# A hybrid encoder trunk on one core: one expert row in eight weighted by ScalarE and added by GpSimd

## The diff under test

For steps whose number in its block of eight is the last (7, 15, ...), in the first six of the eight tiles (three halves), there is no diagonal and no matmul: 96 of the 1024 steps. ScalarE multiplies the 128 x 1024 v rows in place by their coefficients, and GpSimd adds them in place to the tile of x, one step of the loop later, between two steps' gathers. The waits that counted TensorE's sums count the sums of the two engines by separate semaphores.

```diff
...
 
 RING_U, RING_V, RING_DIAG = 6, 8, 4
 AHEAD, LAG_DIAG, LAG_V = 5, 6, 8
+LAG_SCALE = 7
+
+
+def on_pool(g):
+
+    return g < 6 * TILE and g % 8 == 7
+
+
+POOL_BEFORE = [0]
+for _g in range(GATHERS):
+    POOL_BEFORE.append(POOL_BEFORE[-1] + on_pool(_g))
+
+
+def pool_sums(n):
+
+    return POOL_BEFORE[n]
+
+
+def pe_sums(n):
+    return n - POOL_BEFORE[n]
...
             dve.wait_ge(S.act_done, S.mark("act", ("copied", n)))
             if hd == 0 and t >= 2:
                 yield E.summed(TILE * (t - 1))
-                dve.wait_ge(K.v_free, TILE * (t - 1))
+                dve.wait_ge(K.v_free, pe_sums(TILE * (t - 1)))
+                if pool_sums(TILE * (t - 1)):
+                    dve.wait_ge(K.pool_sum, pool_sums(TILE * (t - 1)))
             idx = K.region("idx", 2, P)[:, t % 2, hd * PK:(hd + 1) * PK].bitcast(u32)
             for i in range(2):
                 src = sc[:, n % 2, i, :]
...
             yield
             g = s - 1
             if 0 <= g < GATHERS:
-                if g >= RING_V:
-                    pool.wait_ge(K.v_free, g - RING_V + 1)
+                if g >= RING_V and on_pool(g - RING_V):
+                    pool.wait_ge(K.pool_sum, pool_sums(g - RING_V + 1))
+                elif g >= RING_V:
+                    pool.wait_ge(K.v_free, pe_sums(g - RING_V + 1))
                 pool.indirect_dma_start(v[:, g % RING_V, :], None, K.dram["peer_v"],
                                         bass.IndirectOffsetOnAxis(idx[:, (g // TILE) % 2, g % TILE:g % TILE + 1], 0)
                                         ).then_inc(K.v_arrived[g % RING_V], 16)
+            g = s - LAG_V
+            if 0 <= g < GATHERS and on_pool(g):
+                pool.wait_ge(K.scaled, pool_sums(g + 1))
+                if pool_sums(g):
+                    pool.wait_ge(K.pool_sum, pool_sums(g))
+                if g >= TILE:
+                    pool.wait_ge(K.x_done, g // TILE)
+                xt = K.region("x", NT, D)[:, (g // TILE) % NT, :]
+                nc.gpsimd.tensor_tensor(xt, xt, v[:, g % RING_V, :], ALU.add).then_inc(K.pool_sum, 1)
             yield
 
     def vector(self):
...
             g = s - LAG_V - 1
             if g >= 0 and g % TILE == TILE - 1:
                 t = g // TILE
-                dve.wait_ge(K.v_free, g + 1)
+                dve.wait_ge(K.v_free, pe_sums(g + 1))
+                if pool_sums(g + 1):
+                    dve.wait_ge(K.pool_sum, pool_sums(g + 1))
                 nc.vector.tensor_tensor(x[:, t % NT, :], x[:, t % NT, :], K.ps[:, 0:2, :].rearrange("p b n -> p (b n)"), ALU.add).then_inc(K.x_done, 1)
                 self.added_n = t + 1
             yield
...
                     dve.wait_ge(K.sig_done, G + 1)
                     dve.wait_ge(K.xg_done, G + 1)
                     if G >= 4:
-                        dve.wait_ge(K.diag_done, 4 * (G - 3))
+                        dve.wait_ge(K.diag_done, pe_sums(4 * (G - 3)))
+                        if pool_sums(4 * (G - 3)):
+                            dve.wait_ge(K.scaled, pool_sums(4 * (G - 3)))
                     nc.vector.tensor_tensor(coef[:, at], xg[:, at], z[:, at], ALU.mult).then_inc(K.coef_done, 1)
             yield
...
         act = nc.scalar
         ident = K.con("ident")
         dots, sq, xg, z, coef = (K.at(AT["dots"] + 16 * i, 16) for i in range(5))
-        diag = K.region("diag", RING_DIAG, P)
+        v, diag = K.region("v", RING_V, D), K.region("diag", RING_DIAG, P)
         one = K.con("one")
         for s in range(-AHEAD, GATHERS + LAG_V + 2):
             if s >= 4 and s < GATHERS + 4:
...
                     act.wait_ge(K.sig_steps, 3 * G + 3)
                     nc.scalar.activation(z[:, at], z[:, at], ACT.Exp, scale=-1.0).then_inc(K.sig_done, 1)
             g = s - LAG_DIAG
-            if 0 <= g < GATHERS:
+            if 0 <= g < GATHERS and not on_pool(g):
                 act.wait_ge(K.coef_done, g // 4 + 1)
-                if g >= RING_DIAG:
-                    act.wait_ge(K.v_free, g - RING_DIAG + 1)
-                nc.scalar.activation(diag[:, g % RING_DIAG, :], ident, ACT.Copy, scale=coef[:, g % 16:g % 16 + 1]).then_inc(K.diag_done, 1)
+                if pe_sums(g) >= RING_DIAG:
+                    act.wait_ge(K.v_free, pe_sums(g) - RING_DIAG + 1)
+                nc.scalar.activation(diag[:, pe_sums(g) % RING_DIAG, :], ident, ACT.Copy, scale=coef[:, g % 16:g % 16 + 1]).then_inc(K.diag_done, 1)
+            g = s - LAG_SCALE
+            if 0 <= g < GATHERS and on_pool(g):
+                act.wait_ge(K.coef_done, g // 4 + 1)
+                act.wait_ge(K.v_arrived[g % RING_V], 16 * (g // RING_V + 1))
+                nc.scalar.activation(v[:, g % RING_V, :], v[:, g % RING_V, :], ACT.Copy, scale=coef[:, g % 16:g % 16 + 1]).then_inc(K.scaled, 1)
             yield
 
     def tensor(self):
...
         v, diag = K.region("v", RING_V, D), K.region("diag", RING_DIAG, P)
         for s in range(-AHEAD, GATHERS + LAG_V + 2):
             g = s - LAG_V
-            go = 0 <= g < GATHERS
+            go = 0 <= g < GATHERS and not on_pool(g)
+            last = TILE - 1
+            while go and on_pool(g // TILE * TILE + last):
+                last -= 1
             if go:
-                pe.wait_ge(K.diag_done, g + 1)
+                pe.wait_ge(K.diag_done, pe_sums(g) + 1)
                 pe.wait_ge(K.v_arrived[g % RING_V], 16 * (g // RING_V + 1))
                 if g % TILE == 0 and g:
                     pe.wait_ge(K.x_done, g // TILE)
-                nc.tensor.matmul(K.ps[:, 0, :], diag[:, g % RING_DIAG, :], v[:, g % RING_V, 0:512], start=(g % TILE == 0), stop=(g % TILE == TILE - 1),
+                nc.tensor.matmul(K.ps[:, 0, :], diag[:, pe_sums(g) % RING_DIAG, :], v[:, g % RING_V, 0:512], start=(g % TILE == 0), stop=(g % TILE == last),
                                  skip_group_check=True)
             yield
             if go:
-                nc.tensor.matmul(K.ps[:, 1, :], diag[:, g % RING_DIAG, :], v[:, g % RING_V, 512:D], start=(g % TILE == 0), stop=(g % TILE == TILE - 1),
+                nc.tensor.matmul(K.ps[:, 1, :], diag[:, pe_sums(g) % RING_DIAG, :], v[:, g % RING_V, 512:D], start=(g % TILE == 0), stop=(g % TILE == last),
                                  skip_group_check=True).then_inc(K.v_free, 1)
+            if 0 <= g < GATHERS:
                 self.summed_n = g + 1
             self.at = s + 1
             yield
```

More of the change, by code:

```diff
@@ L1928, in place @@
                 yield E.summed(TILE * (t - 1))
-                act.wait_ge(K.v_free, TILE * (t - 1))
+                act.wait_ge(K.v_free, pe_sums(TILE * (t - 1)))
+                if pool_sums(TILE * (t - 1)):
+                    act.wait_ge(K.pool_sum, pool_sums(TILE * (t - 1)))
             yield a.inc(nc.scalar.activation(hb[:, t % 2, :], y[:, c, :], ACT.Copy), ("h placed", c), n=D)
@@ L2433, in program @@
     K.experts = Experts(K)
-    K.u_free, K.v_free, K.x_done, K.sq_done, K.xg_done, K.z_made, K.sig_steps, K.sig_done, K.coef_done, K.diag_done = (
-        nc.alloc_semaphore(n) for n in ("u_free", "v_free", "x_done", "sq_done", "xg_done", "z_made", "sig_steps", "sig_done", "coef_done", "diag_done"))
+    K.u_free, K.v_free, K.pool_sum, K.scaled, K.x_done, K.sq_done, K.xg_done, K.z_made, K.sig_steps, K.sig_done, K.coef_done, K.diag_done = (
+        nc.alloc_semaphore(n) for n in ("u_free", "v_free", "pool_sum", "scaled", "x_done", "sq_done", "xg_done", "z_made", "sig_steps", "sig_done", "coef_done", "diag_done"))
     K.u_arrived = [nc.alloc_semaphore(f"u_arrived{i}") for i in range(RING_U)]
```

## What the kernel has to compute

```python
def peer_ffn(h, w_query, sub_keys, u_tab, v_tab):
    ...
        top, pos = lax.top_k(cand, PEER_TOPK)
        eidx = jnp.take_along_axis(cidx, pos, axis=-1)
        gate = jax.nn.softmax(top, axis=-1)
        act = jax.nn.gelu(jnp.einsum("bthkd,btd->bthk", u_tab[eidx], hb).astype(jnp.float32))
        coef = (gate * act).astype(hb.dtype)
        return jnp.einsum("bthk,bthkd->btd", coef, v_tab[eidx])
...
        x = x + peer_ffn(rms_norm(x, ffn_norm[l]), peer_w_query[l], peer_sub_keys[l], peer_u[l], peer_v[l])
```

## The kernel as it stood

| quantity | value |
|---|---|
| median of 3 runs | 3542.62 us (3541.88 to 3547.3) |
| profiled execution: its time, its span | 3545.82 us, 3544.5 us |
| TensorE matmul busy | 3116.5 us, 88% |
| VectorE busy | 2542.6 us, 72% |
| GpSimd busy | 2257.4 us, 64% |
| ScalarE busy | 1131.8 us, 32% |
| gathers, of u and of v | 1024 and 1024, 1073.87 MB |
| mean granted TensorE clock | 0.95 of full speed |

### Its profile

How to read it: one execution, slowest core, us unless ns; L and a number is a source line. 1 busy time by engine, 2 the same in 40 slices (tenths; PEclk the granted TensorE clock), 3 DMA queues, 4 the chain that set the end, 5 groups by cost and what they waited for, 6 DMA issues and landing times. The chain is left out here.

```text
span 3544.5 us, 38707 instructions
## 1 busy us (share of the span) xinstructions
PE 3116.5 (88%) x10776; PEld 1762.1 (50%) x10776; DVE 2542.6 (72%) x6594; ACT 1131.8 (32%) x3683; POOL 2257.4 (64%) x2052
## 2 busy tenths in 40 slices
PE   7787799899899989999899979989999977787777
PEld 6676566445455556546465536535545532332222
DVE  3463498997965799886856899788875777777554
ACT  2221232433423333433324333243323322222222
POOL 0000176776777776676767776677677677777776
PEclk9877799999999999999999989999999999999999
DMA  5101399998999999998999999999899999999998
GB/s 205 47 38 54 118 367 384 331 362 295 364 375 410 368 399 380 348 337 290 341 411 403 374 340 385 359 332 341 309 373 410 377 391 408 406 403 406 406 407 354
DMA packets 311605, 1188.01 MB, mean 335 GB/s; under 512 B 34528, under 2 KB 34528, under 8 KB 300000
## 3 DMA queue, kind: packets, MB, share of 16 engines
q0 software_dynamic: 294912, 1073.87, 79.6%
q1 hardware_dynamic: 16480, 111.67, 8.2%
HBM read 1183.31 MB, written 2.10 MB: 334 GB/s over the span
## 5 line engine op out<-in xcount | busy, mean ns | idle before, releaser
L2132 POOL DMA_INDIRECT arena<-in_peer_u,arena x1024 | 1136.7, 1110 | 757.9 <-DVE arena L1975 420.2
L2160 DVE SCALAR_TENSOR_TENSOR arena<-arena 128x1024 f32<-128x1024 f32 x1024 | 1252.2, 1223 | 421.1 <-DMA arena<-in_peer_u,arena 390.8
L2140 POOL DMA_INDIRECT arena<-in_peer_v,arena x1024 | 1120.5, 1094 | 512.3 <-PE ps L2242 294.2
L2238 PE MATMUL ps<-arena 128*128 128x512 f32 x2048 | 1110.5, 625 | 217.4 <-ACT arena L2223 172.3
L2242 PE MATMUL ps<-arena 128*128 128x512 f32 x2048 | 1090.9, 615 | 9.4 <-ACT arena L1936 5.5
L2238 PEld LDWEIGHTS ps<-arena 128*128 128x128 f32 x2048 | 373.2, 196 | 596.4 <-ACT arena L2223 289.0
L2242 PEld LDWEIGHTS ps<-arena 128*128 128x128 f32 x2048 | 385.7, 196 | 341.8 <-issue 318.3
L2223 ACT ACTIVATE arena<-arena 128x128 f32<-128x128 f32 x1024 | 389.5, 392 | 322.6 <-DVE arena L2188 255.3
L2211 ACT ACTIVATE arena<-arena 128x4 f32<-128x4 f32 x256 | 75.8, 296 | 788.2 <-DVE arena L2182 781.3
L416 PE MATMUL ps<-arena 128*128 128x256 f32 x896 | 235.3, 388 | 4.5 <-DVE arena L356 3.4
L416 PEld LDWEIGHTS ps<-arena 128*128 128x128 f32 x896 | 171.0, 194 | 108.4 <-issue 91.1
(11 more groups left out here) (351 smaller groups left out, 3353.1 us busy)
## 6 DMA issues: line engine op xcount, KB each, us to landing
arena<-in_w_in SPq DMA_DIRECT2D x36, 1024.0 KB, 8.2
arena<-in_w_out SPq DMA_DIRECT2D x16, 1024.0 KB, 8.9
arena<-in_peer_wq SPq DMA_DIRECT2D x16, 1024.0 KB, 8.0
arena<-in_peer_u,arena POOLq DMA_INDIRECT x1024, 7.8
arena<-in_peer_v,arena POOLq DMA_INDIRECT x1024, 7.7
arena<-in_w_in SPq DMA_DIRECT2D x8, 848.0 KB, 11.2
arena<-in_w_in SPq DMA_DIRECT2D x4, 1120.0 KB, 8.6
arena<-in_w_in SPq DMA_DIRECT2D x4, 1040.0 KB, 6.8
```

The costliest lines, as they stand in the source:

```text
L2132: pool.indirect_dma_start(u[:, g % RING_U, :], None, K.dram["peer_u"], bass.IndirectOffsetOnAxis(idx[:, (g // TILE) % 2, g % TILE:g % TILE ...
L2140: pool.indirect_dma_start(v[:, g % RING_V, :], None, K.dram["peer_v"], bass.IndirectOffsetOnAxis(idx[:, (g // TILE) % 2, g % TILE:g % TILE ...
L2160: nc.vector.scalar_tensor_tensor(u[:, s % RING_U, :], u[:, s % RING_U, :], 1.0, hb[:, (s // TILE) % 2, :], ALU.mult, ALU.mult, accum_out=d ...
L2238: nc.tensor.matmul(K.ps[:, 0, :], diag[:, g % RING_DIAG, :], v[:, g % RING_V, 0:512], start=(g % TILE == 0), stop=(g % TILE == TILE - 1), ...
```

## A guess before measuring

It took TensorE and GpSimd as both near full in the first six tiles. Adds paid at 160 us against 65 us of relief, with some smoothing, gave 30 to 95 us longer: 3575 us, range 3475 to 3670 us.

## Timing with the edit

Change in run time: +3.5%.

| kernel | median, us | ratio to before, 95% interval |
|---|---|---|
| before | 3543.18 (3541.88 to 3547.3) | 1 |
| changed | 3665.03 (3660.11 to 3673.43) | 1.0346 (1.0332 to 1.036) |

The change makes the kernel 122 us slower. From the page of the changed kernel, the lines of engine time, of GpSimd's adds and of ScalarE's scalings.

A forecast was written before the change was run, and what follows sets the result against it.

The forecast's parts named there:

- TensorE's relief: In the first six tiles, 96 x 1.72 us, 165 us, of matmuls leave TensorE; 65 us of it was to come back.
- The share of 40%: Where GpSimd waits for TensorE's sums, 40% of the 165 us taken from TensorE was to come back, 65 us.
- The adds themselves: GpSimd's 96 adds over 128 x 1024, taken at 2.8 us each with the issue, 270 us.
- the discount at the end: Net put at 30 to 95 us longer, low end likelier, as six and eight buffers smooth over some of it.
- the buffers' smoothing: Rings of six and eight buffers were to smooth over some of the added time, making the low end, 30 us, likelier.
- the 40% that it hadn't charged: The rest of the adds' 270 us, after 60% was taken as paid in full by the gathers behind them.
- the adds' share: Where GpSimd doesn't wait, the gathers behind pay the add in full: 60% of 270 us, 160 us.

## Looking back

### Why the prediction was wrong in size

**The main cause.** The kernel became 122 us slower (3543.2 to 3665.0 us) because GpSimd, which issues every gather of expert rows, had to run the adds in the same queue, with too little slack to hide them. With the adds left out altogether the kernel took 3483.0 us, so the adds cost 182 us. With the adds cut to 4 columns it took 3496.6 us, and with those small adds and GpSimd kept busy for about 3 us by clearing memory ahead of each, which leaves VectorE's products at their usual length, 3645.5 us. That is 149 of the 168 us between the small adds and the full ones.

**The account by GpSimd's steps**, from its busy time, issue and waits in 666 to 2886 us, divided by the steps in it (703 before, 720.5 without adds, 669 after). In us a step: busy with gathers, busy with adds, gaps in which it issues and waits for nothing, waits for other engines, and the step itself, 2220 us divided by the steps.

| kernel | gathers | adds | issue | waits | step |
|---|---|---|---|---|---|
| before | 2.27 | 0 | 0.50 | 0.39 | 3.16 |
| without the adds | 2.28 | 0 | 0.53 | 0.27 | 3.08 |
| changed | 2.32 | 0.30 | 0.53 | 0.16 | 3.32 |

Between the last two rows, the adds and the lengthened gathers put 0.35 us on a step (0.30 and 0.05). The waits give up 0.11, about a third, and the other 0.24 us lengthens the step, from 3.08 to 3.32: over the 768 steps of the first six tiles that makes an estimate of 184 us, beside the 182 us measured.

**The direction was right.** The forecast was 3575 us with a chance of 0.60 for slower, on the ground that GpSimd was nearly as full as TensorE. The measured time is just inside the range of 3475 to 3670 us.

**TensorE's relief was sized right.** The forecast let 40% of 165 us come back, 65 us; measured without any adds, ScalarE's scalings kept, it was 61 us. The share of 40% was a guess, and what kept the rest was not isolated. Without the adds, between 666 and 2886 us, VectorE waited 216.4 us for u rows, and GpSimd still spent 91% of the time on gathers and issue (2021.5 of 2220 us).

**The adds themselves were sized about right.** The estimate was 270 us with issue. GpSimd was busy 280 us longer with the adds than without them (2550.4 against 2270.3 us): 231 us are the adds, and the rest is that its gathers took longer, which the forecast did not have, so the two come near each other partly by luck. The page "GPSIMD Engine Reference" of the Trainium skill, in its section 3.1, gives 4497 ns for an add over 2048 fp32 columns; half of that, as an estimate for 1024 columns, is 2.25 us. The trace has 2.405 us on average, 7% more.

**The step that failed was the discount at the end.** The prediction let 60% of the adds' time through, 160 us, took off the 65 us of relief, and so had 95 us. It then took the buffers' smoothing off again, down to a range of 30 to 95 us with the low end likelier, and forecast 32 us. But the 40% that it hadn't charged was that smoothing already. By the runs 182 of about 280 us came through, 65%, and 61 us came back, so the sum before the discount was nearly right. Of the 90 us by which the forecast fell short, 63 us are this discount (95 less 32), 22 us the adds' share (182 against 160) and 4 us the relief (61 against 65). Why rings of six and eight buffers hid only about a third was not isolated.

**Two costs were missed.** The first is that an add holds VectorE. Its product of 1.22 us took up to 3.84 us, and 89 of its instructions were lengthened, 183 us in all. It holds both ways: a gather that GpSimd issues right after an add takes 1.41 us on average, and the others 1.12. Of these 96 gathers, the 70 at which a VectorE instruction ran on past the add's end by over 0.2 us took 1.50 us, the other 26 took 1.16. The kernel before shows the same without any add: the 505 gathers that began with over 0.3 us of VectorE's product still to run took 1.49 us on average, the 1260 that began with no such remainder of any VectorE instruction took 0.96, and the 147 that began under a maximum or its index, a reduction or an instruction with an operand in PSUM took 0.94. So a part of GpSimd's 1.13 us a gather, which the forecast took as its own, goes with VectorE's products; no run changed this alone.

The page "SBUF — State Buffer" of the Trainium skill, section "Who interferes with whom", says that a VectorE instruction with two SBUF inputs contends with a GpSimd instruction that reads SBUF, and not with one that only writes it. The traces agree on both halves: under the adds the product took up to 3.84 us, and under GpSimd's clears of 900 columns, which only write, its longest was 1.36 us. The clears did lengthen 37 instructions with a single operand, by 24 us in all.

What the holding costs in time seems small here, though. It comes to 1.91 us for each of the 96 adds; as much plain VectorE work in the same 96 steps raised the time by 87 us when GpSimd had only the 4-column adds (3496.6 to 3583.4 us), and by nothing that the runs can tell when GpSimd also had its clears (3645.5 and 3645.4 us). The changed kernel came 20 us over the kernel with the clears, although those kept GpSimd longer (3.09 against 2.53 us between two gathers in the timeline). Some of the change's time may thus be the holding itself; it wasn't measured apart from the adds, and that share stays open.

The second is the tile's end. The last step of each of the six tiles was one of GpSimd's, and the next tile's first matmul waited for it through VectorE's closing add: TensorE waited 60.5 us there, 23.7 before. With the fourth step of eight taken instead, it waited 23.4 us and the kernel took 3648.1 us, so this is 17 of the 122 us. Not all of that wait is the add's: with the adds left out, but the last step still not TensorE's, it waited 39.9 us.

**What didn't matter.** ScalarE's scalings of 1.13 us fit: with them and no adds, the kernel was faster than before. The granted TensorE clock, 0.950 of full speed over the span before, was 0.937 without the adds and 0.922 after, and TensorE was busy 88%, 86% and 83% of the span; an effect of that on the time wasn't tried apart.

### What to carry to other kernels

An engine that issues the gathers has no free time just because its busy share is 64%: count its busy time, its issue gaps and its waits per step in the stretch concerned. Here the waits were 0.39 us of a step of 3.16, and about two thirds of the time put in the queue came through. When work is moved between two nearly full engines, price both sides by steps and take slack off only once. And a two-operand add on GpSimd also lengthened the instructions of VectorE that ran beside it and read two operands from SBUF, so VectorE's instructions have to be looked at too. Its busy time grew by 179 us here, which seems to have cost little, as it would else have waited for rows.

### What was not expected of the hardware

- A VectorE instruction with two SBUF operands that starts under an add runs until the add ends, however short it is: one of 128 x 4 elements, with a median of 0.160 us, took up to 2.807 us.
- A GpSimd add over 4 columns, which looks like nothing, took 44 us in 96 steps and together with its waits cost 14 us (3496.6 against 3483.0 us). By itself it takes 0.22 us; 33 of the 44 us are in 42 adds that began beside an instruction of VectorE, the longest 2.55 us.
- A gather issued by GpSimd took 0.96 us on average when it began with under 0.3 us of VectorE's work still to run, and 1.49 us when it began under VectorE's two-operand product, in the kernel before the change already.
- VectorE's extra work, worth 87 us when it was alone, was free beside GpSimd's clears. Two costs measured one at a time didn't add up.
